# A third of the low halves of split weights, made on GpSimd instead of VectorE

### What does this kernel compute?

```python
h = rmsnorm(x); u = h @ w_in                 # 1024 -> IN_COLS
x = x + concat(rglru(u), ssd(u), gdn(u), s5(u)) @ w_out   # four recurrent mixers
x = x + cross_attend(rmsnorm(x), k, v, w_q, w_o)          # 4 heads, 256 memory tokens
x = x + (silu(h2 @ w_gate) * (h2 @ w_up)) @ w_down        # h2 = rmsnorm(x)
y = rmsnorm(x)
```

### What was edited?

GpSimd makes low half n where n % 3 is 2, with the same subtraction, under a semaphore of its own; TensorE and SyncE wait for the semaphore that belongs to n. GpSimd makes it at the head of the section in which VectorE did, ahead of the mixers' pieces woven in after it.

```diff
+        def low_half(eng, n):
+            if n % 3 == 2:
+                eng.wait_ge(w_lo_pool, n // 3 + 1)
+            else:
+                eng.wait_ge(w_lo_done, n - n // 3 + 1)
...
         def pe_weights(eng, s):
-            eng.wait_ge(w_lo_done, s.w + 1)
+            low_half(eng, s.w)
...
         def dve_splits(eng, now, upto):
             for n in range(now, upto):
-                eng.wait_ge(w_hi_done, n + 1)
-                width = W_WIDTH[n]
-                eng.tensor_tensor(wlo[n % SPLITS][:, 0:width], raw[n % RAWS][:, 0:width],
-                                  whi[n % SPLITS][:, 0:width].bitcast(F32), ALU.subtract).then_inc(w_lo_done, 1)
+                if n % 3 < 2:
+                    eng.wait_ge(w_hi_done, n + 1)
+                    split_low(eng, n).then_inc(w_lo_done, 1)
+
+        def split_low(eng, n):
+            width = W_WIDTH[n]
+            return eng.tensor_tensor(wlo[n % SPLITS][:, 0:width], raw[n % RAWS][:, 0:width],
+                                     whi[n % SPLITS][:, 0:width].bitcast(F32), ALU.subtract)
...
+        def pool_section(eng, i):
+            before = SECS[i - 1].after if i else 0
+            for n in range(min(N_W, before + SPLIT_AHEAD) if i else 0, min(N_W, SECS[i].after + SPLIT_AHEAD)):
+                if n % 3 == 2:
+                    eng.wait_ge(w_hi_done, n + 1)
+                    split_low(eng, n).then_inc(w_lo_pool, 1)
...
         def sp_weights(eng, now, upto):
             for n in range(now, upto):
                 if n >= RAWS:
-                    eng.wait_ge(w_lo_done, n - RAWS + 1)
+                    low_half(eng, n - RAWS)
...
-            weave(pool, nothing, pool_mixer)
+            weave(pool, pool_section, pool_mixer)
```

More of the change, by code:

```diff
@@ L530, in program @@
         raw_loaded = [sem(f"raw_loaded{s}") for s in range(RAWS)]
-        w_hi_done, w_lo_done = sem("w_hi_done"), sem("w_lo_done")
+        w_hi_done, w_lo_done, w_lo_pool = sem("w_hi_done"), sem("w_lo_done"), sem("w_lo_pool")
         ld_loaded = [sem(f"ld_loaded{s}") for s in range(LDS)]
@@ L2515, in _ @@
         def _(pool):
-            def nothing(eng, i):
-                return
             pool.wait_ge(const_loaded, 16 * 4)
-            weave(pool, nothing, pool_mixer)
+            weave(pool, pool_section, pool_mixer)
         @block.sync
```

### What does the profiler show before the change?

How to read it: one execution, slowest core, us unless ns; L and a number is a source line. 1 busy time by engine, 2 the same in 40 slices (tenths; PEclk the granted TensorE clock), 3 DMA queues, 4 the chain that set the end, 5 groups by cost and what they waited for, 6 DMA issues and landing times.

```text
span 4321.8 us, 63677 instructions
## 1 busy us (share of the span) xinstructions
PE 3784.8 (88%) x24260; PEld 3637.3 (84%) x24260; DVE 2839.4 (66%) x5238; ACT 1805.0 (42%) x2852; POOL 197.7 (5%) x208
## 2 busy tenths in 40 slices
PE   5688878898888999897899988899988889999998
PEld 4677876798788899887899978799978779998998
DVE  6668663377767666776765785766685666666545
ACT  4445431254444353444343444343444443434333
POOL 0000010000001000000010000000100000100000
PEclk8888978599999999998999989999999999999999
DMA  4454434344353233344233334233335223334333
GB/s 130 156 167 135 149 101 148 111 129 139 122 173 100 89 112 117 101 138 127 83 121 103 120 113 153 79 115 103 116 113 167 69 86 98 104 115 137 107 127 110
DMA packets 253055, 517.02 MB, mean 120 GB/s; under 512 B 21840, under 2 KB 151376, under 8 KB 252240
## 3 DMA queue, kind: packets, MB, share of 16 engines
q1 hardware_dynamic: 252752, 512.96, 37.6%
HBM read 457.94 MB, written 54.93 MB: 119 GB/s over the span
## 4 chain that ended last, share of the span: by engine, by line
PE 49%; DVE 22%; DVEq 7%; ACT 7%; DMA 5%; PEld 4%; issue 4%; ACTq 1%; SPq 0%; PEldq 0%
PE banks L381 14%; PE banks L383 13%; PE banks L382 13%; DVE wlo_sb L934 3%; DVE uc_sb L1028 2%; DVE m_p_sb L1915 2%; ACT whi_sb L760 2%; DVEq L999 2%; PE banks L1357 1%; PE banks L1363 1%; DVE rstd_sb L1092 1%; DMA x_sb<-x_t 1%; PE banks L1366 1%; PEld banks L383 1%; DVE acc_sb L943 1%
## 5 line engine op out<-in xcount | busy, mean ns | idle before, releaser
L381 PE MATMUL banks<-hh_sb,whi_sb 128*128 128x384 f32 (+2 forms) x3552 | 1227.3, 346 | 202.3 <-DVE wlo_sb L934 73.3
L934 DVE TENSOR_TENSOR wlo_sb<-raw_sb,whi_sb 128x1024 fp32r<-128x1024 f32 (+1 forms) x732 | 894.0, 1225 | 494.5 <-ACT whi_sb L760 486.2
L382 PE MATMUL banks<-hh_sb,wlo_sb 128*128 128x384 f32 (+2 forms) x3552 | 1188.7, 335 | 0.0
L383 PE MATMUL banks<-hl_sb,whi_sb 128*128 128x384 f32 (+2 forms) x3552 | 1186.4, 334 | 0.0
L381 PEld LDWEIGHTS banks<-hh_sb,whi_sb 128*128 128x128 f32 x3552 | 699.4, 197 | 250.1 <-issue 86.3
L760 ACT ACTIVATE whi_sb<-raw_sb 128x1024 fp32r<-128x1024 f32 (+1 forms) x732 | 762.0, 1051 | 161.9 <-PE banks L383 90.8
L382 PEld LDWEIGHTS banks<-hh_sb,wlo_sb 128*128 128x128 f32 x3552 | 702.0, 198 | 0.4 <-issue 0.3
L383 PEld LDWEIGHTS banks<-hl_sb,whi_sb 128*128 128x128 f32 x3552 | 699.3, 197 | 0.0
L381 PE MATMUL banks<-g_hi_sb,whi_sb 128*128 128x384 f32 (+2 forms) x1568 | 537.6, 343 | 68.6 <-DVE x_sb L1127 44.2
L382 PE MATMUL banks<-g_hi_sb,wlo_sb 128*128 128x384 f32 (+2 forms) x1568 | 524.8, 335 | 0.0
L383 PE MATMUL banks<-g_lo_sb,whi_sb 128*128 128x384 f32 (+2 forms) x1568 | 524.7, 335 | 0.0
(11 more groups left out here) (410 smaller groups left out, 4891.3 us busy)
## 6 DMA issues: line engine op xcount, KB each, us to landing
raw_sb<-w SPq DMA_DIRECT2D x624, 512.0 KB, 3.5
raw_sb<-ws_dram SPq DMA_DIRECT2D x48, 512.0 KB, 3.5
raw_sb<-vo_dram SPq DMA_DIRECT2D x48, 512.0 KB, 3.6
uc_dram<-uc_sb SPq DMA_DIRECT2D x90, 192.0 KB, 3.9
ldb_sb<-x_t SPq DMA_DIRECT2D x40, 192.0 KB, 3.2
ldb_sb<-y_dram SPq DMA_DIRECT2D x40, 192.0 KB, 2.9
x_sb<-x_t SPq DMA_DIRECT2D x5, 1536.0 KB, 8.8
y_t<-x_sb SPq DMA_DIRECT2D x40, 192.0 KB, 1.9
```

The source lines that it names most:

```text
L381: eng.matmul(out, xh, yh, start=first, stop=False)
L382: eng.matmul(out, xl, yh, start=False, stop=False)
L383: return eng.matmul(out, xh, yl, start=False, stop=last)
L934: eng.tensor_tensor(wlo[n % SPLITS][:, 0:width], raw[n % RAWS][:, 0:width], whi[n % SPLITS][:, 0:width].bitcast(F32), ALU.subtract).then_i ...
```

### How long did it take before?

| what | before |
|---|---|
| median of 3 runs | 4319.04 us |
| profiled execution, its span | 4323.61 us, 4321.8 us |
| TensorE matmul busy | 3784.8 us (88%) |
| VectorE busy | 2839.4 us (66%) |
| ScalarE busy | 1805.0 us (42%) |
| GpSimd busy | 197.7 us (5%) |
| mean granted clock of TensorE | 0.921 |

### What did the forecast say?

The chain that ended last was 49% TensorE and 22% VectorE, with weights first passing ScalarE and VectorE. Relief of 72 us, less up to 37 us for later low halves, gave 25 to 60 us net: 4277 us, range 4225 to 4322 us.

### What happened to the run time?

The kernel now needs 0.95% more time.

| | before | after |
|---|---|---|
| median of four runs | 4317.09 us (4314.97 to 4322.67) | 4360.18 us (4354.4 to 4363.01) |
| ratio | | 1.0095, 95% interval 1.0081 to 1.0110 (quotient of the medians: 1.0100) |
| VectorE busy, instructions | 2839.4 us, 5238 | 2744.8 us, 4994 |
| GpSimd busy | 197.7 us | 800.5 us |
| TensorE matmul busy, mean granted clock | 3784.8 us, 0.921 | 3788.2 us, 0.919 |

What follows compares the result with a forecast made beforehand.

Steps and rivals of the forecast that it cites:

- The relief of VectorE: Low halves leaving VectorE: a third of the some 216 us that low and high halves hold on the path, 72 us.
- VectorE's idle wait for high halves: VectorE stands idle 486 us until ScalarE has finished a high half; a third of that was to go.
- GpSimd's subtraction takes 2.2 to 2.8 us: GpSimd's 128x1024 low half: estimated from its smaller products, about 1.3 us more than on VectorE.
- TensorE's later low halves: TensorE waited directly for low halves 86 times; a third of these, 1.3 us later each, gives back up to 37 us.
- the 25 to 60 us that the prediction expected: Whole kernel: the net gain expected from relieving VectorE, after TensorE's later low halves and the chain closing up elsewhere.
- The change takes 299 us of busy time off VectorE: VectorE loses 244 of 732 low halves at 1.22 us each, about 299 us of busy time, most of it off the path.
- throughput is no limit: GpSimd takes on 244 low halves, some 600 us beside 198 us of work, which it has room for.
- The way to the other side: In-order GpSimd delays low halves and masks behind each other, some 70 mask sets at 1 us: about 4360 us; slower, chance 0.14.

### Why was the prediction wrong: VectorE was blocked while GpSimd subtracted?

The prediction was 4277 us, in a range of 4225 to 4322 us; the time was 4360.18 us against 4317.09 us before, 1.0095 times as long (interval 1.0081 to 1.0110).

**Main cause.** While GpSimd subtracts two tensors in SBUF, VectorE's instructions that start after it and read two tensors of SBUF, and some copies and scalings of one, are held until about its end (five of the mixers' products of 128x512, usually 0.68 us, started some 0.5 us after a subtraction and took 2.87 to 2.92 us). The low halves moved to GpSimd thus gave more than half of the 299 us taken off VectorE back to it, as waiting inside other instructions. With GpSimd's subtraction replaced by filling zeros, all semaphores kept and GpSimd busy for as long (797.4 us against 800.5 us), VectorE's same 4994 instructions took 2578.4 us instead of 2744.8 us, 166 us less, and the kernel took 4277.74 us instead of 4360.18 us. That is 1.0095 - 0.9906 = 0.0189 of the time before, or 82 us; taken from end to end, the two intervals leave 66 to 98 us. Some 22 us of it stand in TensorE's matmuls, which were busy for 3766.6 us instead of 3788.2 us at a mean granted clock of 0.926 of full speed instead of 0.919 (means over stretches at 1.2 and at 2.4 GHz); the rest is waiting. As extra work beside the unchanged kernel, the subtraction and the zeros differed by 71 us, and VectorE's busy time by 159 us.

The Trainium skill, "SBUF — State Buffer", section "Who interferes with whom", states this as a rule: a VectorE instruction with two SBUF inputs contends with a GpSimd instruction that reads SBUF, not with one that only writes it, and the ports that the two engines share are an exclusive lock. The trace agrees: a mixer product of 0.68 us took up to 2.92 us beside GpSimd's subtraction of 2.83 us, and at most 0.69 us beside its fills. This page of the Trainium skill also says that copies and scalings by a scalar, where their operands allow a mode that takes both ports, can contend with GpSimd. The trace agrees: a copy of 128x3, 0.163 us in the mean before, took 0.288 us in the kernel with the subtractions and 0.202 us in the one with the fills.

The points of the prediction one by one:

- *The relief of VectorE lies on the path with a third of 216 us, some 72 us.* The size was met: with every third low half made by nobody the kernel took 4239.89 us against 4315.45 us, 76 us less. That is an upper bound for the relief, since TensorE then waits for none of these low halves at all. That a third of the high half's share belongs to the relief was not shown. VectorE's idle wait for high halves, of which the prediction expected a third to go, fell only from 486 to 384 us; the sum did not use it.
- *GpSimd's subtraction takes 2.2 to 2.8 us.* Right: 2.47 us in the mean, and part of that is time in which VectorE held it (2.93 to 2.96 us where a mixer product had started just ahead). The Trainium skill's "GPSIMD Engine Reference", section "Key points", puts VectorE at about twice GpSimd's speed in elementwise work. The trace agrees: the medians here are 1.22 and 2.41 us.
- *TensorE's later low halves give back up to 37 us.* Met as a bound: with zeros filled by GpSimd the kernel took 38 us longer than with nobody making them. In that comparison TensorE is spared the whole latency and not only what GpSimd takes beyond VectorE, and the fills held a few of VectorE's small copies as well (its busy time was 2578.4 against 2556.4 us), so 38 us is an upper bound. Relief and latency together are free of this: with the zeros the kernel took 4277.74 us, 38 us less than before, inside the 25 to 60 us that the prediction expected.
- *The change takes 299 us of busy time off VectorE, and the price is GpSimd's speed; throughput is no limit.* This is the step that failed: it counted GpSimd's work as off VectorE and put contention between the two at nothing. VectorE's busy time fell by 95 us, not 299. The sum had two terms, -72 and +37, and lacked the third, +82 us. The measured steps are -76, +38 and +82 us, against 4360.18 - 4317.09 = +43 us in all; each is the difference of two of the kernels in a row, so that they add up by construction and their sum proves nothing beyond their sizes.
- *The way to the other side: masks behind low halves and low halves behind masks, about 4360 us.* The number was met by luck, the mechanism was not. With zeros instead of the subtraction GpSimd worked in the same order, and the kernel was faster than before; and in the trace of the change TensorE's matmuls wait for no mask of GpSimd at all, its weight loads once for 0.4 us.

The masks' own rows before the change carried a hint: GpSimd's products of one shape took 1283 ns in one place and 1563 ns in another, and one of VectorE's scans had a maximum of 1551 ns at a median of 460. The prediction explained neither.

### What carries over to other kernels?

Work moved from VectorE to GpSimd can come back as waiting on VectorE while the instruction there reads SBUF: count beside GpSimd's latency how much of VectorE's other work reads two tensors of SBUF, since that can stand still meanwhile. Here 603 us of subtraction on GpSimd made VectorE's other instructions 166 us longer than fills of the same length did, and the kernel 82 us longer; that outweighed the 38 us that the change gained with the fills. Look at the maximum beside the median of unchanged instructions: an unchanged median with a maximum longer by one instruction of the other engine was the mark of such a hold here.

### What was not expected?

- Extra work that nobody needs cost 62 us even without reads: zeros written by GpSimd over a used weight buffer kept it from its next load, and ScalarE's wait for loads rose from 19 to 78 us. TensorE's matmuls also waited longer for the masks that GpSimd makes behind this work, 12 us against 1. How the 62 us divide was not tested.
- Instructions as small as a scaling of 128x4 and a copy of 128x3 were held for up to a whole subtraction of GpSimd: the scaling took 743 ns in the mean instead of 175, the longest copy 2397 ns against a median of 161.
- The hold went both ways: where a mixer product on VectorE had started 0.01 us ahead of GpSimd's subtraction, the product took its usual 0.68 us and the subtraction 2.93 to 2.96 us, against its median of 2.41 us.
- VectorE's sum of an SBUF tensor and a PSUM bank was not held: 513 ns in the mean over 400 instructions, with and without GpSimd's subtractions, and 557 ns at most against 556.
